# Gated attention: split squares, later products for the second pair, earlier state update

**Profiler page.** The page is one execution under the profiler, slowest core; times in us unless marked ns, Lnnn a source line. Parts: engine busy times, 40 slices in busy tenths (PEclk is TensorE's granted clock), DMA queues, the critical chain, the costliest instruction groups (busy, mean ns, idle before and its releaser), DMA issues. The chain is left out here.

```text
span 2058.2 us, 29111 instructions
## 1 busy us (share of the span) xinstructions
PE 2042.5 (99%) x11424; PEld 1679.4 (82%) x11424; DVE 1424.0 (69%) x2131; ACT 976.8 (47%) x1323; POOL 223.6 (11%) x391
## 2 busy tenths in 40 slices
PE   9999999999999999999999999999999999999998
PEld 8778788778777878888888888888888888888887
DVE  6687668756866688766757776766656668766477
ACT  5454544455445447655546544545433334433333
POOL 3000000000000003245301121111100000000000
PEclk9999999999999999999999999999999999999999
DMA  6143252425142525367566787776977657756664
GB/s 188 53 122 116 70 167 60 134 62 170 57 123 62 175 68 168 126 227 217 190 225 209 251 315 265 271 279 236 339 245 267 194 193 230 241 195 194 193 219 162
DMA packets 244329, 374.36 MB, mean 182 GB/s; under 512 B 18032, under 2 KB 119504, under 8 KB 244192
## 3 DMA queue, kind: packets, MB, share of 16 engines
q1 hardware_dynamic: 213536, 275.82, 41.4%
q0 software_dynamic: 30656, 96.67, 13.9%
HBM read 272.81 MB, written 99.61 MB: 181 GB/s over the span
## 5 line engine op out<-in xcount | busy, mean ns | idle before, releaser
L1781 DVE TENSOR_TENSOR w_lo<-w_b,w_hi 128x1024 fp32r<-128x1024 f32 x142 | 173.6, 1224 | 154.3 <-ACT w_hi L1748 154.0
L1748 ACT ACTIVATE w_hi<-raw 128x1024 fp32r<-128x1024 f32 x142 | 150.1, 1059 | 232.3 <-PE main L71 98.3
L1781 DVE TENSOR_TENSOR w_lo<-raw,w_hi 128x1024 fp32r<-128x1024 f32 x142 | 173.7, 1224 | 111.4 <-ACT w_hi L1748 111.2
L1748 ACT ACTIVATE w_hi<-w_b 128x1024 fp32r<-128x1024 f32 x142 | 150.0, 1057 | 157.5 <-PE aux L71 79.7
L69 PE MATMUL main<-xT_lo,w_hi 128*128 128x512 f32 x512 | 210.4, 411 | 0.0
L71 PE MATMUL main<-xT_hi,w_hi 128*128 128x512 f32 x512 | 200.1, 391 | 0.0
L70 PE MATMUL main<-xT_hi,w_lo 128*128 128x512 f32 x512 | 199.7, 390 | 0.0
L1137 DVE TENSOR_TENSOR w_lo<-raw,w_hi 128x1024 fp32r<-128x1024 f32 x114 | 138.8, 1221 | 70.9 <-ACT w_hi L811 69.2
L69 PE MATMUL main<-x_lo,w_hi 128*128 128x512 f32 x448 | 174.3, 389 | 0.2 <-ACT z L2092 0.2
L69 PE MATMUL sc<-x_lo,w_hi 128*128 128x512 f32 x448 | 174.3, 389 | 0.2 <-ACT z L2092 0.2
L70 PE MATMUL sc<-x_hi,w_lo 128*128 128x512 f32 x448 | 174.3, 389 | 0.0
(11 more groups left out here) (306 smaller groups left out, 4499.4 us busy)
## 6 DMA issues: line engine op xcount, KB each, us to landing
raw<-in_w_in_dram SPq DMA_DIRECT2D x80, 512.0 KB, 3.9
h_dram<-z SPq DMA_DIRECT2D x64, 512.0 KB, 4.0
raw<-h_dram SPq DMA_DIRECT2D x112, 256.0 KB, 2.7
w_b<-h_dram SPq DMA_DIRECT2D x112, 256.0 KB, 2.8
h_dram<-h_s SPq DMA_DIRECT2D x48, 512.0 KB, 4.0
raw<-in_w_out_dram SPq DMA_DIRECT2D x32, 512.0 KB, 3.5
raw<-in_w_ff_dram SPq DMA_DIRECT2D x32, 512.0 KB, 6.2
w_b<-in_w_ff_dram SPq DMA_DIRECT2D x32, 512.0 KB, 6.2
```

Source lines behind the costliest of these rows:

```text
L1748: act.activation(hi, slot_tile(ff, m), ACT.Copy).then_inc(ff.hi_done, 1)
L1781: dve.tensor_tensor(lo, slot_tile(ff, m), hi.bitcast(F32), ALU.subtract).then_inc(ff.lo_done, 1)
```

**Timings so far.**

| what | value |
|---|---|
| median of 3 runs | 2060.31 us |
| profiled execution | 2059.97 us, span 2058.2 us |
| TensorE (PE) busy | 2042.5 us, 99% of the span |
| VectorE (DVE) busy | 1424.0 us, 69% |
| ScalarE (ACT) busy | 976.8 us, 47% |
| granted TensorE clock | 0.999 of full speed |
| products of the sums of squares (L587) | 32 records for 16 products |
| TensorE idle before L587, until the state update (L1232) | 7.3 us, 14 times, weight loads counted beside matmuls |

**Reference program.**

```python
def rms_norm(x, g):
    y = x * lax.rsqrt(jnp.mean(jnp.square(x), axis=-1, keepdims=True) + 1e-6)
    return y * g

# hybrid mixer, 2048 tokens, width 1024
q, k, v, g, a_low, c_b, c_c, c_h, xq = split(h @ w_in)
log_a = log_sigmoid(a_low @ w_gate_up + b_gate) / 16
o = gla_chunked(q, k, v, log_a)          # 4 heads, dk 64, dv 128
y_gla = rms_norm(o, gla_norm_g) * silu(g)
y_conv = c_b * causal_short_conv(c_c * c_h, conv_w)
y_xa = memory_cross_attention(xq, mk, mv)
mix = concat([y_gla, y_conv, y_xa]) @ w_out
x = layer_norm(alpha * x + mix)
x = layer_norm(alpha * x + square(relu(x @ w_ff1)) @ w_ff2)
```

**Modification.** The squares are written twice by ScalarE, once in full and once rounded into a free part of `y_hi`; VectorE writes the difference into `y_lo`; the product with ones is two single passes over the two parts instead of one product in full precision. The first pair's first product stands one quarter of a column tile later. The second pair's products stand behind pieces 0 and 2 of the next block's output projection instead of behind the last quarters of their own block. VectorE does the last state update of the first pair ahead of the key exponents of the second pair.

```diff
 X_BEFORE = (0, 6, 9, 13)
+NORM_PIECES = (0, 2)
 Y_TILE = [6, 7, 4, 0, 1, 5, 2, 3]
+SQ_TILE = [2, 3]
...
         ones = sb("ones", [P, P])
+        ones_r = sb("ones_r", [P, P], F32R)
         few = sb("few", [P, 28])
...
         sq_ready, rms_ready, on_ready = sem("sq_ready"), sem("rms_ready"), sem("on_ready")
+        sq_split, ones_ready = sem("sq_split"), sem("ones_ready")
         gin_ready, yraw_ready, yhi_ready, y_ready = sem("gin_ready"), sem("yraw_ready"), sem("yhi_ready"), sem("y_ready")
...
                 aux_turn(t, AUX_GLA + AUX_PAIR * hp + 5 + e)
-                pe.wait_ge(sq_ready, 4 * t + 2 * hp + e + 1)
-                pe.matmul(aux[:, :], ones[:, :], rr[:, e, :], start=True, stop=True).then_inc(aux_done, 1)
+                pe.wait_ge(sq_split, 4 * t + 2 * hp + e + 1)
+                if t == hp == e == 0:
+                    pe.wait_ge(ones_ready, 1)
+                pe.matmul(aux[:, :], ones_r[:, :], y_lo[:, SQ_TILE[e], :], start=True, stop=False)
+                pe.matmul(aux[:, :], ones_r[:, :], y_hi[:, SQ_TILE[e], :], start=False, stop=True).then_inc(aux_done, 1)
...
                         output_piece(t, J_OUT_A, piece // 4, piece % 4)
+                        if piece in NORM_PIECES:
+                            mean_square(t - 1, 1, NORM_PIECES.index(piece))
                 pe.wait_ge(sc_free[0], SC_USES * t + SC_FIRST + 4)
...
                     attend(t, 0, c)
-                quarters(3)
+                quarters(4)
                 mean_square(t, 0, 0)
-                quarters(5)
+                quarters(4)
                 mean_square(t, 0, 1)
...
                     attend(t, 1, c)
-                quarters(1)
-                mean_square(t, 1, 0)
-                quarters(1)
-                mean_square(t, 1, 1)
+                quarters(2)
                 assert done == 32
...
                 row_piece(NBLK, 4 * half, i, c, y_hi, y_lo, 2 * K_ORDER[i])
+                if piece in NORM_PIECES:
+                    mean_square(NBLK - 1, 1, NORM_PIECES.index(piece))
                 if piece == X_PIECES[0]:
...
                 for e in range(2):
-                    act.activation(rr[:, e, :], oT[:, e, :], ACT.Square).then_inc(sq_ready, 1)
+                    act.activation(rr[:, e, :], oT[:, e, :], ACT.Square)
+                    act.activation(y_hi[:, SQ_TILE[e], :], oT[:, e, :], ACT.Square).then_inc(sq_ready, 1)
...
             steps = Steps(act, act_step, 0)
+            act.activation(ones_r[:, :], ones[:, :], ACT.Copy).then_inc(ones_ready, 1)
             mixer_block(0, False, steps)
...
                 ins.then_inc(aux_free, 1)
+
+            def square_low(t, hp, e):
+                dve.wait_ge(sq_ready, 4 * t + 2 * hp + e + 1)
+                dve.tensor_tensor(y_lo[:, SQ_TILE[e], :], rr[:, e, :], y_hi[:, SQ_TILE[e], :].bitcast(F32),
+                                  ALU.subtract).then_inc(sq_split, 1)
...
                 exponents_q(t, 1)
+                update_state(t, 0, 3)
                 exponents_k(t, 1)
+                square_low(t, 0, 0)
                 silu(t, 0)
-                update_state(t, 0, 3)
+                square_low(t, 0, 1)
                 next_split(t, J_B0)
...
                 update_state(t, 1, 3)
+                square_low(t, 1, 0)
                 next_split(t, J_B1)
+                square_low(t, 1, 1)
                 silu(t, 2)
```

**After the run.** New time over old: 1.0113, so slower.

The changed kernel takes 2083.99 us (median of 4 runs, 2082.33 to 2085.23) against 2060.33 us for the kernel before (median of 4): ratio 1.0113, interval 1.0095 to 1.013. It is 23.7 us slower, about twice the loss that was forecast.

The account below looks back on a forecast made before the run. The prediction took TensorE to bound the kernel; its net losses, 3 x 2.7 + 2.5 + 4 x 0.4 = 12.2 us, rounded down for waits that slack absorbs, gave 2071.5 us, between 2065 and 2077.

Parts of the forecast that it names:

- The saving on TensorE: Sums-of-squares products: passes and waits removed are worth at most 2.85 us a block, 11.4 us in four.
- The chain behind the second product: Behind the second pair's second product: VectorE and ScalarE chain of 8.2 us, losing 2.7 us net at three block boundaries.
- The first pair: VectorE gets two subtractions ahead of the next key products; that attend starts about 0.4 us later, four times.
- The last boundary: Behind the last block: about 2.5 us lost, since loads of normalised rows start after the second product's serial chain.
- The other side: Chain after the second product shorter than it looks, no bank waited for, saved passes show: 2052 us; faster 0.07.

**Why the prediction was right in its direction and wrong in its size.**

The forecast was slower, 2071.5 us, between 2065 and 2077. The measured time is 2083.99 us, 7 us beyond the range. Two steps failed. The sum had no term for the clock, which fell to half around the end of each wait and cost 7.4 us; and the first wait was put at the wrong bank, too late in the order of TensorE's work, which cost about 0.8 us more at each of three block boundaries than was counted.

**Main cause.** The kernel works on four blocks of tokens, and a block's output projection is done in the next block, in 16 pieces, each of which needs a free bank for its sums. The second head pair's products of the sums of squares were moved behind pieces 0 and 2 of this projection. A serial chain on ScalarE and VectorE starts at their results: inverse root, the last gate's sigmoid, its product, the low parts, then the first transposed bank. TensorE needs links of this chain soon after. It waits 4 times, 17.4 us in all, before piece 3 for the gate bank, and is then granted half its clock for 6.8, 3.4, 6.8 and 3.4 us. Moving the products alone, in the kernel before, took 2083.46 us against 2060.69; putting them back in the changed kernel took 2061.88.

**The saving on TensorE: right, but spent elsewhere.** Each product was taken as 0.46 us instead of 0.86 and more; the trace shows 0.48. No wait for the state update is left before these products.

**The chain behind the second product: right as a mechanism, the first wait missed.** The prediction took the wait to be for the bank of the first row transposes of the block, which those before piece 6 need again, 4.2 us long. The trace has it before piece 3, 4.58 us long at three boundaries and 3.71 at the last, for the bank of the last gate tile, which the same chain frees earlier. That 4.58 lies near 4.2 is chance: it is another wait, at another time. The wait that was named exists too: with the gate's sigmoid and product put ahead of the second pair's inverse roots and normalisation, the kernel took 2077.18 us and TensorE waited 3.2 us at each of three boundaries, before piece 6. The missed one costs more, since pieces 3 to 5 (4.1 us) come behind it: in the terms of the prediction, from the end of the last attend, the bank of piece 3 is released at 13.6 us (383.14 to 396.7), and the transposes then stand at 17.7 us at full clock, not at 16.9. That is 0.8 us a boundary. With spare passes in the wait, which kept the full clock, they stood at 17.9 us (380.72 to 398.58).

**The clock: missing from the sum.** The prediction priced idle time as idle time only. After 4.58 us of it the granted clock was 0.50 (1.2 GHz) instead of 1.00 (2.4 GHz), and passes started every 0.43 us instead of 0.23. With 19 spare passes, whose result nobody reads, in each of the four waits, the kernel took 2076.6 us against 2083.99, so the clock is 7.4 of the 23.7 us, the largest single error. The Trainium skill, TensorE: Matmul & The Clock Gate, section "What's actually happening", has the low clock as the default that activity releases; the trace agrees, 1.00 at work and 0.50 behind the wait. The same page of the Trainium skill, section "Terms", takes as the price of low time that time multiplied by one less the share of the clock that is left: by it, an estimate, the 20.4 us at half clock would cost 10.2 us. The run with spare passes measured 7.4, and the measurement decides. Part of the low time lies in the waits themselves, where it costs nothing: behind block 0 the window from 188 to 190 us, still idle, has a clock of 0.61.

**The first pair: right in kind, too small.** Two subtractions, which VectorE got before the second pair's keys, were to make the second pair's first attend (the step that turns masked scores into output) 0.4 us later a block, net of the passes saved; the prediction's own figures, VectorE 0.9 us later with 0.66 us of slack, give only 0.2. From the last copy of the first pair's output to the last of the second's, block 0 takes 39.93 us after and 38.97 before, block 1 39.61 and 38.96: 0.65 to 0.96 us. TensorE waits 1.0 to 1.3 us for the first masked scores. In block 1 that attend starts 0.2 us later against the first of these copies (18.21 us behind it, 18.03 before); the rest comes at the next two, where VectorE has no slack left either: it ends the second masked scores 0.10 us before their use, where it was 0.53 us.

**The last boundary: right in kind, too small.** It was put at 2.5 us. From the first to the last transposes of normalised rows into `sc` (784.1 to 815.3 before, 803.7 to 840.0 after) 31.2 us became 36.3, the wait of 3.71 us and the half clock included: 5.1 us more, against 0.7 us saved between ScalarE's last copy of the low-rank gate product and the first of them (174.77 us before, 174.05 after).

**The account.** The forecast was 12.5 us short. The clock is 7.4 of them. An estimate of the rest, from the rows above: the missed first wait 3 x 0.8 = 2.4, the first pair about 4 x 0.4 = 1.6, and 1.0 us was rounded off the sum of 12.2 us for slack that did not show. At full clock, with the spare passes, the loss was 2076.6 - 2060.69 = 15.9 us, and the forecast 11.2.

**The other side.** The strongest case for a faster kernel, at 2052 us, had no bank waited for. With the products back in their old place no gate bank was waited for at the boundaries, and it still took 2061.88 us: against the passes saved stood waits of 4.1 us for masked scores, 3.6 us for the low parts of the squares, both from VectorE, and 1.8 us for ScalarE.

**What to carry to other kernels.**

When a product is moved to where TensorE has other work, list every bank that the work behind it needs, in order, and find for each who frees it and what stands ahead of that in its engine's order; the first one that hangs on the moved product decides, not the one whose slack was seen to be small. Price an idle time of TensorE of several us as the wait and the half clock that can follow it, here 7.4 us on 17.4. A cheaper product on TensorE gave nothing here, where VectorE paid for it and had only 0.66 us of slack before the next attention.

**What was not expected of the hardware.**

Idle times of equal length went with different stretches at half clock: three waits of 4.58 us with 6.8, 3.4 and 6.8 us, one of 3.71 us with 3.4 us. In the kernel before with the products alone moved, the same four waits went with 3.4, 3.4, 6.8 and 3.4 us: behind block 0 a wait of 4.58 us that ended at 188.97 us went with 3.4, and one of the same length that ended at 190.26, in the changed kernel, with 6.8. In the changed kernel the long stretches began while TensorE still waited, so that not all of them was paid. With the gate's work put first and waits of 3.2 us at three boundaries, two went with 3.4 us at half clock and one with none, and one of 3.0 us went with 6.8 us. So the length of a wait alone did not settle what followed it, and a small shift in when the wait falls may be worth some us; no run measured how many. Spare passes whose result nobody reads kept the clock at 2.4 GHz, and cost nothing behind three blocks, where TensorE would have waited anyway; behind the last, where part of the wait was already filled, they cost 0.46 us.
